# Reading back expert outputs in two parts: three groups during the last experts, the last group by indirect loads

**Trace summary.** One profiled execution on the slowest core, in us unless ns is written; L12 is line 12 of the kernel. 1 busy time (PEld: TensorE's weight loads), 2 busy tenths in 40 slices (PEclk: granted clock), 3 DMA queues, 4 the chain that ended last, 5 costly groups with the idle time before them and its releaser, 6 DMA issues. The chain is left out here.

```text
span 960.9 us, 13628 instructions
## 1 busy us (share of the span) xinstructions
PE 859.2 (89%) x5240; PEld 749.0 (78%) x5240; DVE 410.5 (43%) x582; ACT 267.5 (28%) x354; POOL 153.8 (16%) x258
## 2 busy tenths in 40 slices
PE   7989999999999999999999879998499999999500
PEld 3468889999999999999999568887488888888300
DVE  1368785482451524424152554655511111111176
ACT  2343322311231322213131323342122222222252
POOL 2023330000000000000000021011223333333131
PEclk9999999999999999999999999999589999999855
DMA  9801215604535141533504347323778999971185
GB/s 339 317 2 67 87 66 181 215 1 129 181 100 172 53 155 47 176 109 96 174 23 176 101 142 277 122 90 141 296 280 318 341 339 337 352 281 60 70 315 185
DMA packets 111134, 166.14 MB, mean 173 GB/s; under 512 B 11911, under 2 KB 83687, under 8 KB 110039
## 3 DMA queue, kind: packets, MB, share of 16 engines
q1 hardware_dynamic: 96471, 138.64, 41.9%
q0 software_dynamic: 10656, 21.53, 5.9%
q10 hardware_dynamic: 3960, 5.33, 1.6%
HBM read 147.94 MB, written 34.40 MB: 190 GB/s over the span
## 5 line engine op out<-in xcount | busy, mean ns | idle before, releaser
L1864 PE MATMUL PS<-hT_hi,w_hi 128*128 128x344 f32 x672 | 146.7, 327 | 0.0
L1864 PE MATMUL PS<-hT_lo,w_hi 128*128 128x344 f32 x672 | 142.7, 320 | 0.0
L1864 PE MATMUL PS<-hT_hi,w_lo 128*128 128x344 f32 x672 | 141.6, 319 | 0.0
L2082 PEld LDWEIGHTS PS<-hgT,wgu 128*128 128x128 f32 x1024 | 122.0, 196 | 16.5 <-issue 13.9
L2082 PE MATMUL PS<-hgT,wgu 128*128 128x128 f32 x1024 | 122.5, 279 | 1.6 <-DVE hgT L1719 1.6
L1864 PEld LDWEIGHTS PS<-hT_hi,w_hi 128*128 128x128 f32 x672 | 112.4, 188 | 3.4 <-issue 3.3
L1864 PEld LDWEIGHTS PS<-hT_lo,w_hi 128*128 128x128 f32 x672 | 113.6, 189 | 0.0
L1864 PEld LDWEIGHTS PS<-hT_hi,w_lo 128*128 128x128 f32 x672 | 111.9, 188 | 0.0
L1719 DVE COPY hgT<-PS 128x512 f32<-128x512 f32 x32 | 22.1, 692 | 164.9 <-PE PS L2075 164.9
L1368 DVE TENSOR_TENSOR w_lo<-wraw,w_hi 128x1024 fp32r<-128x1024 f32 x28 | 34.2, 1222 | 84.7 <-ACT w_hi L1052 84.7
L1987 PE MATMUL PS<-wo_hi,mt_hi 128*128 128x512 f32 (+1 forms) x144 | 58.6, 407 | 8.7 <-DVE mt_lo L1525 8.7
(11 more groups left out here) (240 smaller groups left out, 1238.2 us busy)
## 6 DMA issues: line engine op xcount, KB each, us to landing
ada_raw<-in_w_ada_dram SPq DMA_DIRECT2D x16, 1024.0 KB, 7.3
wgu<-in_w_exp_gate_dram SPq DMA_DIRECT2D x32, 512.0 KB, 4.8
wgu<-in_w_exp_up_dram SPq DMA_DIRECT2D x32, 512.0 KB, 10.1
wd<-in_w_exp_down_dram SPq DMA_DIRECT2D x32, 512.0 KB, 10.4
wraw<-in_w_in_dram SPq DMA_DIRECT2D x28, 512.0 KB, 6.9
adaV<-in_w_ada_dram SPq DMA_DIRECT2D x8, 1024.0 KB, 11.1
yg<-expert_outs SPq DMA_DIRECT2D x8, 1024.0 KB, 6.8
merged<-mg POOLq DMA_DIRECT2D x8, 516.0 KB, 2.9
```

Source lines behind the costliest of these rows:

```text
L1864: mm = pe.matmul(PS[:, REGION[region] + t, 0:THIRD], a[hslot][:, k, :], b[:, k, t * THIRD:(t + 1) * THIRD], start=(k == 0 and j == 0), sto ...
L2082: mm = pe.matmul(PS[:, bank, j * P:(j + 1) * P], wgu_[:, j, k, :], hgt[:, k, :], start=(k == 0), stop=(k == KD - 1))
```

**Timings so far.**

| | before |
|---|---|
| median of 3 runs | 959.74 us |
| the profiled execution's own time | 962.58 us |
| its span | 960.9 us |
| PE busy | 859.2 us (89%) |
| DVE busy | 410.5 us (43%) |
| ACT busy | 267.5 us (28%) |
| POOL busy | 153.8 us (16%) |
| HBM read, written | 147.94 MB, 34.40 MB |
| DMA share, 910 to 920, 930 to 940, 950 to 961 us | 0.81, 0.96, 0.31 |

**Task.**

```python
g_idx = jnp.argmax(grp_logits, axis=-1)
...
top_v, top_i = lax.top_k(sel, TOP_K_IN_GROUP)
top_w = jax.nn.softmax(top_v, axis=-1) * p_g
expert_id = g_idx[..., None] * EXPERTS_PER_GROUP + top_i
...
act = jax.nn.silu(gate) * up * combine[..., None]
f = jnp.einsum("btef,efd->btd", act, w_exp_down)
...
x = x + gt2 * rms_norm(f, g_post_ffn)
```

**Modification.** Experts 24 to 31 (the last group, `EARLY` = 24) scatter into a second tensor, `late_dram`; the others go to `out_dram` as before. SyncE loads all nine tiles of `out_dram` as soon as experts 0 to 23 have stored, tile q when expert 24 + q - 1 has left its gate and up weights: tile 0 goes into a buffer of the stage before, tile q into the place of weight buffer q - 1. When all experts have stored, GpSimd issues nine indirect loads from `late_dram` over the same tiles, 8 KB for each token of the last group; all other indices are out of bounds, and their rows are left alone. Those indices (`late_row`) are made by two VectorE instructions in each of the three routing batches. As rows of `out_dram` that no expert writes are now read, it is filled with zeros by eight stores during the v stage, and ScalarE's queue copies it to `late_dram` in eight parts during the projections. The closing stage's loops are unrolled.

```diff
+        FILL, FILL_N = NQ - 1, 2 * TOK * D // P // 4 // (NQ - 1)
+        FILLED = out_dram.rearrange("r d -> (r d)").rearrange("(p a b n) -> p a b n", p=P, b=4, n=FILL_N)
+        EARLY = NE - EPG
...
-        yg = e("yg", [P, 4, 2, D], F32)
+        yg = [Place(nc, at, END)(f"yg{i}", [P, 2 * D], F32) for i, at in enumerate([mt_at] + wgu_at)]
...
+                if looped or q <= NQ:
+                    sp.dma_start(FILLED[:, bass.ds(q - 2, 1)].rearrange("p a b n -> p (a b) n"),
+                                 none_u[:, 0:FILL_N].bitcast(F32).unsqueeze(1).to_broadcast([P, 4, FILL_N])).then_inc(filled, 16)
...
+            for par in range(2):
+                sp.wait_ge(eo_out[par], 16 * (EARLY // 2))
+            for q in range(NQ):
+                sp.wait_ge(gu_mm, EARLY + q if q else EARLY)
+                arrived, count = Y_IN[q % 4]
+                wait(sp, arrived, count + 16 * (q // 4))
+                sp.dma_start(yg[q][0:rows_of(q, False), :], y_rows(q)).then_inc(arrived, 16)
...
-            for q in range(4):
-                load_y(q, q, 0, False)
...
+                to = late_dram if isinstance(n, int) and n >= EARLY else out_dram
+                pool.indirect_dma_start(to, bass.IndirectOffsetOnAxis(idx[s % IX][:, 1:2], 0),
...
+            def late_rows(q):
+                r = rows_of(q, False)
+                arrived, count = Y_IN[q % 4]
+                wait_apart(pool, arrived, count + 16 * (q // 4 + 1), pool_passed)
+                wait_apart(pool, hg_in[q % 4], LATE_IN + 16 * (q // 4), pool_passed)
+                pool.indirect_dma_start(yg[q][0:r, :], None, late_dram.rearrange("(t k) d -> t (k d)", k=2),
+                                        bass.IndirectOffsetOnAxis(late_row[0:r, q:q + 1], 0),
+                                        bounds_check=TOK - 1, oob_is_err=False).then_inc(hg_in[q % 4], 16)
...
+            for q in range(4):
+                late_rows(q)
+            for q in range(NQ):
+                f_root(q, q % 2, False)
+                if q + 4 < NQ:
+                    late_rows(q + 4)
...
+                act.dma_start(late_dram[bass.ds(row, 2 * TOK // HD), :], out_dram[bass.ds(row, 2 * TOK // HD), :]
+                              ).then_inc(filled, 16)
...
+                link(dve.tensor_scalar(late[:, :], gid[:, :], NGR - 1.5, float(PAST_ALL), ALU.is_lt, ALU.mult))
+                dve.tensor_tensor(late_row[:, q0:q0 + NB], late[:, :], tidu[:, q0:q0 + NB, 0, 0], ALU.add
+                                  ).then_inc(late_made, 1)
```

More of the change, by code:

```diff
@@ L106, in trunk_step @@
     out_dram = nc.dram_tensor("expert_outs", [2 * TOK, D], F32).ap()
+    late_dram = nc.dram_tensor("expert_outs_late", [2 * TOK, D], F32).ap()
     merged_dram = nc.dram_tensor("merged", [KD, P, TOK], F32).ap()
@@ L178, in trunk_step @@
         is_row = keep("is_row", [P, 1], F32)
+        late_row = keep("late_row", [P, NQ], U32)
+        late = keep("late", [P, NB], F32)
         lst = keep("lst", [P, NE, 2], U32)
@@ L292, in trunk_step @@
         h2T = w("h2T", [P, 2, KD, P], F32)
+        wd_at = w.at
         wd0, wd2 = [w(f"wd{i}", [P, D], F32) for i in (0, 2)]
@@ L317, in trunk_step @@
         first, second = Place(nc, keep.end, keep.end + 4 * KD * D), Place(nc, ada_at, ada_at + 4 * KD * D)
-        wgu, wd = [], []
+        wgu, wd, wgu_at = [], [], []
         for i in range(RING):
             at = spare if i in (0, 2) else Place(nc, big.at, big.at + 12 * D) if i == 1 else first if i < 6 else second
+            wgu_at.append(at.at)
             wgu.append(at(f"wgu{i}", [P, 2, KD, FE], F32))
@@ L331, in trunk_step @@
         g_post2 = Place(nc, spare_at - 8 * D, spare_at)("g_post2", [P, D], F32)
-        e = Place(nc, keep.end, big.at)
-        yg = e("yg", [P, 4, 2, D], F32)
+        yg = [Place(nc, at, END)(f"yg{i}", [P, 2 * D], F32) for i, at in enumerate([mt_at] + wgu_at)]
+        e = Place(nc, moe_at, wd_at)
         f1 = e("f1", [P, 2, D], F32)
@@ L337, in trunk_step @@
         fj = e("fj", [P, 2, D], F32)
-        fo = e("fo", [P, 2, D], F32)
+        fo = Place(nc, xw_at, END)("fo", [P, 2, D], F32)
         PS = ctx.enter_context(nc.psum_tensor("PS", [P, 8, 512], F32))
@@ L407, in trunk_step @@
         o_out = sem("o_out")
+        o_back = sem("o_back")
+        filled = sem("filled")
+        late_made = sem("late_made")
         f1_made = sem("f1_made")
@@ L489, in trunk_step @@
         Y_IN = ((x_in[0], 2 * X_IN[0]), (x_in[1], 2 * X_IN[1]), (mt_in[0], X_IN[1]), (mt_in[1], X_IN[1]))
+        FILL, FILL_N = NQ - 1, 2 * TOK * D // P // 4 // (NQ - 1)
+        FILLED = out_dram.rearrange("r d -> (r d)").rearrange("(p a b n) -> p a b n", p=P, b=4, n=FILL_N)
+        assert FILL_N <= NQ * NE * 2
+        LATE_IN = 16 * (NE // HG)
+        EARLY = NE - EPG
+        assert EPG == RING == NQ - 1
         THIRD = TOK // 3
@@ L526, in v_over @@
             eng.wait_ge(v_out[1], 16 * 4)
+            eng.wait_ge(filled, 16 * FILL)
         def f_over(eng):
@@ L590, in load_block @@
                 sp.dma_start(wraw[:, slot], w_in_k[:, :, col]).then_inc(w_inn[slot], 16)
+            sp.wait_ge(consts, 3)
             run_steps(sp, step, 2, NQ + 1, 4, 8)
@@ L739, in _, with y_rows @@
             run_steps(sp, load_step, RING, NE, RING, NE - RING, RING)
+            def y_rows(q):
+                if q == 0:
+                    return out_dram[2 * SEQ:2 * TOK, :].rearrange("(p k) d -> p (k d)", k=2)
+                return out_dram[0:2 * SEQ, :].rearrange("(t p k) d -> t p (k d)", p=P, k=2)[q - 1]
+            for par in range(2):
[5 more added lines that the diff above has]
+                sp.dma_start(yg[q][0:rows_of(q, False), :], y_rows(q)).then_inc(arrived, 16)
             sp.wait_ge(down_mm, NE)
@@ L748, in _ @@
                 sp.wait_ge(o_list, 32 * NQ)
+                for q in range(NQ - 4, NQ):
+                    sp.wait_ge(Y_IN[q % 4][0], Y_IN[q % 4][1] + 16 * (q // 4 + 1))
                 with sp.Fori(1, NQ) as c:
@@ L758, in _, with store_y @@
                                      ).then_inc(o_in, 16)
[L760 to L772, removed]
-            for q in range(4):
-                load_y(q, q, 0, False)
-            def store_y(q, s, quad, looped):
+                        wait_apart(sp, o_out, ((c - 1) * NE + x) * 32 + 32, passed)
+                for q in range(NQ):
+                    sp.dma_start(yg[q][0:rows_of(q, False), :], y_rows(q)).then_inc(o_back, 16)
+                sp.wait_ge(o_back, 16 * NQ)
+            def store_y(q):
                 sp.wait_ge(fo_made, q + 1)
-                if not looped and q == 0:
+                if q == 0:
                     sp.dma_start(y_sample.rearrange("b s d -> (b s) d"), fo[0:NS, 0, :]).then_inc(y_out[0], 16)
                 else:
[L782 to L786, removed]
+                    sp.dma_start(y_prompt[0, (q - 1) * P:q * P, :], fo[:, q % 2, :]).then_inc(y_out[q % 2], 16)
+            for q in range(NQ):
+                store_y(q)
             sp.wait_ge(y_out[0], 16 * 5)
@@ L916, in _ @@
             pool.wait_ge(list_made, 4)
+            pool.wait_ge(filled, 16 * (FILL + HD))
             def gather(n, s, oct_):
@@ L933, in answer @@
                 wait_apart(pool, ysb_made, n + 1, pool_passed)
-                pool.indirect_dma_start(out_dram, bass.IndirectOffsetOnAxis(idx[s % IX][:, 1:2], 0),
+                to = late_dram if isinstance(n, int) and n >= EARLY else out_dram
+                pool.indirect_dma_start(to, bass.IndirectOffsetOnAxis(idx[s % IX][:, 1:2], 0),
                                         ysb[:, s % 2, :], None,
@@ L944, in e_step @@
                     answer(n - LAG, s + RING - LAG)
-            run_steps(pool, e_step, 0, NE + LAG, RING, NE, RING)
+            run_steps(pool, e_step, 0, NE + LAG, RING, NE - RING, RING)
             pool.wait_ge(cnt_made, 2)
@@ L968, in _ @@
                         wait_apart(pool, o_dve, m * 3 + 3, pool_passed)
[L969 to L972, removed]
+                        for to in (out_dram, late_dram):
+                            pool.indirect_dma_start(to, bass.IndirectOffsetOnAxis(idx[0][:, 1:2], 0),
+                                                    ysb[:, 0, :], None,
+                                                    bounds_check=2 * TOK - 1, oob_is_err=False).then_inc(o_out, 16)
+                        wait_apart(pool, o_out, m * 32 + 32, pool_passed)
+                pool.wait_ge(o_back, 16 * NQ)
+            def late_rows(q):
[6 more added lines that the diff above has]
+                                        bounds_check=TOK - 1, oob_is_err=False).then_inc(hg_in[q % 4], 16)
             def f_root(q, par, looped):
@@ L978, in f_root @@
                      rstd[0:r, par:par + 1], sum_root)
-            run_steps(pool, lambda q, par, half, looped: f_root(q, par, looped), 0, NQ, 1, NQ)
+            for q in range(4):
+                late_rows(q)
+            for q in range(NQ):
+                f_root(q, q % 2, False)
```

(45 more changed lines are left out.)

**After the run.** Slower: a run takes 2.3% more time than it did.

| | before | after |
|---|---|---|
| median | 959.06 us (4 runs) | 981.57 us (4 runs) |
| ratio, 95% interval | | 1.0233 [1.0214, 1.0252] |
| profiled span | 960.9 us | 979.1 us |

The change made the kernel slower by 22.5 us. The forecast was 956.8 us.

The account below looks back on a forecast made before the run. In the reworked closing stage no matmul runs; between waits for answers and reads VectorE was taken to set the pace. Sum: 959.7 - 3.2 (closing tiles) + 0.3 (fill, copy, routing) = 956.8 us, range 952.5 to 961.0.

Parts of the forecast that it names:

- the zero fill and the copy of it: V stage and projections: 8 MB each where TensorE is busy and transfers have room; with short VectorE routing instructions 0.3 us together.
- The reading of the v stage: Stages taking the fill and its copy: TensorE fills them and transfers have room, so little cost, within 0.3 us together.
- a gain of 3.2 us: Closing stage, from tile 1's scale to tile 8's: seven tiles take 28.4 us instead of 31.6.
- a first sum 1 to 2 us later: Closing stage start: gathers cost GpSimd about 1.0 us each and start no earlier than the old read, delaying the sum.
- tile 1's scale where it was: Closing stage: tile 0's work absorbs most of the first sum's delay, so this scale stays near 922.4 us.
- 4.05 us a tile: Closing stage from tile 1's scale: VectorE's 3.8 us plus a little for the roots, instead of 4.5.
- The feared way: Closing stage: roots queue behind stretched gathers, first sum 2 us late, tiles at 5 us, about 965 us; slower given 0.13.
- the routing: Routing batches: two short VectorE instructions for each, within 0.3 us together with the fill and its copy.

**Why the prediction was wrong.**

**The main cause was counted as nothing.** The forecast said that the zero fill and the copy of it, 8 MB each, lie "in stages that TensorE fills and where transfers have room", and gave them and two short instructions 0.3 us. The fill alone, added to the kernel before, made it 20.7 us slower (980.34 against 959.64 us). Each fill of 1 MB is issued 0.6 to 0.9 us ahead of the load of the next x tile, and that load then lands in 6.7 us instead of 3.7 (medians). The load is part of a loop (x load, ScalarE's squares, GpSimd's roots, VectorE's norm of v, its store, next x load), so a tile of the v stage took 15.5 us instead of 12.5: in the tile that was followed, 2.5 us for the landing and 0.5 for SyncE's issue of the fill. The fills ahead of the loads, with one more ahead of the next stage's first weights, put the end of the v stage back by 17.2 us in the trace of the kernel before with the fill alone, and by 20.2 with the whole change.

**Why the reading misled.** The reading of the v stage was right as an average: DMA share 0.25 and TensorE busy for all of 75 to 150 us before. But a share of 0.25 says that there is room somewhere in the tile, not that there is room in front of the one load that the next tile waits for. And a full TensorE hid a second chain of the same length, without slack: before the change the landing of x (3.9 us), the roots (3.1), the norm of v (4.9) and the step to the next x load (0.6) made up the 12.5 us of a tile. Rows of before told of it: ScalarE waited 1.41 us for x, VectorE 3.06 us for the root of v (`vr`), and the x load was issued only when the v store had been (96.04 and 96.95 us).

**It is what is in flight ahead of the load, and it goes by bytes.** With the same fills issued right behind each x load, the changed kernel took 963.73 us, 17.8 us less. With half the bytes in each fill, the kernel before lost 10.9 us instead of 20.7. With the fills moved to ScalarE's queue at the same moment, it still lost 20.5 us (979.23 against 958.72), and the x loads landed in 6.8 us: another queue is no way around.

**The fill is not all of it.** The kernel before with the fill alone took 980.34 us. Less the 2.5 us that the closing stage gains, that would be 977.8, and the changed kernel took 981.57. About 3.7 us come with the other parts of the change, where the forecast had 0.3 for all of them and the fill together; part of them shows in the traces when the first v tile is stored, at 72.46 us with the whole change and at 70.73 with the fill alone.

**TensorE's clock fell, beside the path.** After a wait of 3.91 us in one tile TensorE's granted clock was 0.52 between 115.8 and 118.3 us, about its lower level of 1.2 GHz, and its matmuls came 0.43 us apart instead of 0.23; from 118.3 us on it was 1.00 again. The Trainium skill, page "TensorE: Matmul & The Clock Gate", section "What's actually happening", says that a gate passes half or all of the clock's pulses by how busy TensorE has been lately. The rows here agree. TensorE lost about 1.2 us of work by it in that tile (half of the 2.5 us at the lower level). But the loop that sets the pace holds no matmul, and TensorE waited for x four times, 11.6 us in all, between 95 us and the end of the stage; so no row shows that the clock added to the stage's time.

**The closing stage came out nearly as forecast.** The forecast was a gain of 3.2 us there: a first sum 1 to 2 us later, tile 1's scale where it was, and then 4.05 us a tile instead of 4.5. Measured from the last copy of an expert's result, the first sum came 1.2 us later (11.9 against 10.7), tile 1's scale 0.7 later (20.6 against 19.9), seven tiles took 27.6 us instead of 31.6, 3.9 each, and from the last scale to the end it took 7.7 instead of 6.9. Together that is a gain of 2.5 us. The tiles gained 4.0 where 3.2 was forecast. The start was mis-sized: the first gather was issued 5.9 us after the last scatter, where the first read had been issued 5.0 after it, and less than half of the 1.2 us was absorbed. The longer end had no term.

**The feared way was there in part.** The strongest case for slower was that GpSimd's gathers, stretched by VectorE's work, would hold up the roots until a tile took 5 us. The gathers were stretched, from about 1.0 to about 2.0 us, and GpSimd's gather and root, back to back, did set the pace while gathers were left: 4.2 us for each of four tiles, above the 3.8 us of VectorE's own work. Behind them the tiles took 3.7, 4.2 and 3.0 us. So the mechanism was right and its price was 0.4 us a tile, not 1.2.

**The copies and the routing cost little.** From the end of the v stage to the last expert the kernel took 740.1 us before and 740.6 after, with 8 MB of copies in it. That is in line with the reading of room beside TensorE for the copies, though no run has them alone.

**What stays open.** With the fills behind the loads the changed kernel took 963.73 us, still 4.1 more than before, although its closing stage gains 2.4. Its trace puts the end of the v stage 4.0 us later: 1.0 when the first x load of the steady loop is issued, 2.5 in the next four tiles, 13.1 us each instead of 12.5, and 0.5 behind them. The tiles have the fill in flight with the load just ahead of it, and an x load took 4.8 us to land instead of 3.7. The 1.0 us came with slower opening loads, see below, and why they are slower is open. Another 0.8 us lies between the v stage and the last copy of an expert's result. The traces' pieces add up to 2.5 us, and no trace places the other 1.6 of the medians' difference.

**What to carry to other kernels.**

Zeroing or copying "in a stage with room" is only free if it is not in flight when a load on a closed loop starts: look for the load that the next iteration waits for, and place bulk transfers behind it, since another queue gives no protection. A stage where the matmul engine is busy all the time can still have a second loop of the same length; measure that loop, from one issue of its load to the next, before adding anything to it. Here transfers of 1 MB ahead of its load cost 3 us a tile, and right behind it 0.6. A change that needs its data initialised somewhere else is costed there too, with the same care as in the stage it is meant for.

**What was not expected of the hardware.**

The two kernels that have the second tensor for late results ran their opening loads, before any fill and with the same transfers, at a lower rate. The stretch 5 to 25 us moved 395 GB/s in the kernel before, 396, 395 and 395 in the three that add only fills to it, but 368 in the changed kernel and 367 in the one with the fills behind the loads. The load of `wv_raw` was issued at 24.39 us before and at 26.29 after, and the first v tile was stored at 72.46 and 72.07 us in the two, against 70.65 to 71.02 in the four others. This is one trace of each kernel. Whether the second tensor is the cause, and how, was not tried.

An indirect load of the closing stage kept GpSimd 0.97 to 1.04 us for the first four, the first three of them with VectorE idle, and 1.94 to 2.08 us for the five issued later while VectorE worked. The fourth started 0.14 us ahead of VectorE's sum of the tile with 8 rows and took 0.99 us all the same, while the fifth, begun in the middle of VectorE's scale of that tile, took 1.94; which overlaps count was not tried. Each has 128 indices but the first, which has 8 and took 0.97 us.
